# Two inputs also laid out features by tokens, their first transposes left out, and the memory's norm moved into the first attention

## The chip, the cores and the metric

The kernel runs on one core of one Trainium2 chip. The metric is device time in microseconds (us) for one execution of the whole kernel; lower is better. Before and after are compared as kernels run on the same chip.

## The reference, cut to what matters

Two deep blocks follow each other, each with two layers, on a sequence of 256 tokens of 1024 features. The part that the change touches is the start of the first layer:

```
x = x + hybrid_mixer(rms_norm(x, norm_mix[l]), ...)          # neighbourhood attention + grouped attention
x = x + memory_cross_attention(rms_norm(x, norm_mem_q[l]), rms_norm(mem, norm_mem_kv[l]), ...)
x = x + conv_ffn(rms_norm(x, norm_ffn[l]), ...)
rms_norm(a, g) = a * rsqrt(mean(a * a, features) + 1e-6) * g
```

`mem` is 256 tokens of 1024 features too. Everything is in 32-bit floats.

## The kernel before

**Engines.** Each engine has its own instruction queue, written out by hand in one function: `pe_program` (TensorE, PE in the profile), `act_program` (ScalarE, ACT), `dve_program` (VectorE, DVE), `pool_program` (GpSimd, POOL), `sp_program` (SyncE, which issues all transfers). A queue runs in order. Engines wait for one another by counters; `e.wait_ge(signal, key)` blocks the whole queue of its engine until the named step is done.

**Weights.** All weights stream through `RAW`, five buffers of 512 KB, called halves here (W0, W1, ...; `half(h)` in `sp_program`). ACT copies a half into `WH` in a rounded format (its high part), DVE subtracts and writes the rest into `WL`. `highs(key)` and `lows(key)` do so up to three halves (`AHEAD`) beyond the half that the named product uses. A half W(h) is loaded only once DVE is done with W(h-5). PE then forms each product in three matmuls: high weight by high activation, high by low, low by high. A half holds eight 128 by 128 blocks.

**Activations.** `H` and `Lw` are the high and the low parts of the activation, features on partitions and tokens along the row. `x` comes in tokens by features, so PE transposes it (`turn_x`, with the identity matrix in `CST`), ACT and DVE read the result out of PSUM with the norm's gain (`high_x`, `low_x`). The norm's per-token factor is applied later, to results: `squares` on ACT sums squares, `norm` on DVE takes the inverse root by a chain of small dependent instructions (`newton`), `RX` holds it, and `rms_over` spreads it over the partitions by PE into `RB`.

**Start of layer 0.** PE runs dummy matmuls (`occupy`), transposes the first half of x, forms the four query tiles `nq` (W0 to W3; the second half of x is transposed in between), the key tiles `nk` 0 and 1 (W4, W5), and transposes the memory (16 transposes, `memt`), whose norm factor `RM` DVE has applied token by token before. DVE gets both norms in one chain, `first_norms`, after ACT has squared x and the memory.

**First attention.** It handles heads in pairs. For a pair PE forms scores, DVE adds the bias and finds maxima (`maxima`), ACT takes exponentials (`exps`), DVE inverts the sums (`inverse`), POOL scales (`divide`), PE transposes and weighs. Between these steps each engine runs a second list of work, `others`, in a fixed number of steps (`NA_RATES`, `NA_PARTS`). In the first nine steps PE runs the eight steps k0 to k7 of the values `v` (six matmuls each, two steps per half: W6 for k0 and k1, up to W9 for k6 and k7) and the tile `nk` 2 (W10). On ACT the same steps split W9 (at v, 0), W10 (at v, 2), W11 (at v, 4) and W12 (at v, 6), on DVE likewise. ACT and DVE reach these steps behind the exponentials and maxima of the first two heads.

**Memory.** `MEMX` holds the memory features by tokens; ACT and DVE split it with the gain (`memory(k)`) for the memory keys `mk`.

Line L83 in the profile is every matmul, L86 every transpose, L92 ACT copies (weights and activations), L95 ACT functions with a sum, L98, L104, L105 and L108 arithmetic on DVE or POOL, L114 maxima, L80 every transfer issued.

## Time and profile before

| what | value |
|---|---|
| median of 3 runs | 1931.85 us (1929.71 to 1932.27) |
| the profiled execution, whole time | 1932.07 us |
| its span, first to last instruction | 1930.2 us |
| PE, busy share of the span | 99% |
| DVE, ACT, POOL, busy share | 75%, 60%, 20% |
| data read over the span | 326.89 MB, 170 GB/s |
| mean granted TensorE clock | 0.999 |

The span is what the traces show in detail; the whole time is 1.9 us more. Busy shares are means over stages with different limits. The change lies in about the first 90 us, so the rows that matter are those of that stretch. PE is said to be busy while a matmul is in flight.

### The profile page before, as it was taken

Reading aid. Unit: us, or ns where it says so; the run is one execution under the profiler, and the core shown is the slowest. Engines: PE = TensorE matmul, PEld = TensorE weight load, DVE = VectorE, ACT = ScalarE, POOL = GpSimd, SP = SyncE. Lnnn points to the kernel's source line nnn. Section 1 sums busy time; section 2 is a strip of 40 time slices with the busy share of each in tenths; the row PEclk is TensorE's granted clock in tenths of the full one; section 3 lists DMA queues with packets and bytes.
Section 4 is the critical chain, followed back from the end, with each engine's and each line's share of the span. In section 5 each row is a group of like instructions: output and inputs, shape, how many; then the busy total and the mean of one; then the engine's idle time right before and its main releaser. Section 6 shows DMA issues by size and latency. Waiting matters only on the chain.

```text
span 1930.2 us, 30337 instructions
## 1 busy us (share of the span) xinstructions
PE 1904.2 (99%) x11612; PEld 1657.2 (86%) x11612; DVE 1446.3 (75%) x2539; ACT 1160.7 (60%) x2120; POOL 391.5 (20%) x434
## 2 busy tenths in 40 slices
PE   9999999999999999999999999999999999999999
PEld 8878998887899988888987788888888897878887
DVE  5866986576698759765787878866885678887873
ACT  6666764575677546555667556555554666656552
POOL 1110122011012104420112204411440101122430
PEclk9999999999999999999999999999999999999999
DMA  8434656543445655555553356555555544345553
GB/s 296 141 107 139 196 186 237 179 135 125 141 158 198 200 182 183 188 192 171 189 167 99 110 164 198 192 189 185 192 191 190 189 152 149 101 139 181 191 191 126
DMA packets 90688, 329.92 MB, mean 171 GB/s; under 512 B 10032, under 2 KB 10416, under 8 KB 90288
## 3 DMA queue, kind: packets, MB, share of 16 engines
q1 hardware_dynamic: 90544, 327.98, 52.0%
q8 instruction: 93, 1.52, 0.3%
q14 instruction: 51, 0.42, 0.1%
HBM read 326.89 MB, written 1.05 MB: 170 GB/s over the span
## 4 chain that ended last, share of the span: by engine, by line
PE 85%; DVE 8%; ACT 4%; issue 1%; DMA 1%; SPq 0%; POOL 0%; DVEq 0%; ACTq 0%
PE PS L83 83%; DVE WL L98 3%; PE PS L86 2%; DVE TMP L108 2%; ACT TMP L95 2%; ACT WH L92 1%; DVE SM L114 1%; DMA RAW<-wts 1%; DVE X L98 0%; DVE SM L108 0%; DVE SM L98 0%; ACT M L92 0%; ACT M L95 0%; SPq L80 0%; ACT TMP L92 0%
## 5 line engine op out<-in xcount | busy, mean ns | idle before, releaser
L98 DVE TENSOR_TENSOR WL<-RAW,WH 128x1024 fp32r<-128x1024 f32 (+1 forms) x609 | 760.7, 1254 | 318.6 <-ACT WH L92 314.3
L92 ACT ACTIVATE WH<-RAW 128x1024 fp32r<-128x1024 f32 (+1 forms) x609 | 641.1, 1056 | 317.8 <-PE PS L83 312.0
L83 PE MATMUL PS<-WH,GX 128*128 128x512 f32 (+1 forms) x1632 | 525.9, 393 | 5.0 <-DVE GX L98 4.8
L83 PE MATMUL PS<-HX,WH 128*128 128x512 f32 (+1 forms) x1920 | 526.3, 344 | 3.2 <-DVE HX L108 1.5
L83 PE MATMUL PS<-GX,WH 128*128 128x256 f32 (+1 forms) x2176 | 455.9, 302 | 1.6 <-DVE WL L98 0.8
L83 PE MATMUL PS<-HX,WL 128*128 128x256 f32 x1488 | 417.8, 281 | 0.0
L83 PEld LDWEIGHTS PS<-HX,WH 128*128 128x128 f32 x1920 | 332.5, 189 | 49.9 <-DVE WL L98 2.1
L83 PEld LDWEIGHTS PS<-GX,WH 128*128 128x128 f32 x2176 | 350.9, 191 | 21.1 <-issue 1.2
L83 PEld LDWEIGHTS PS<-WH,GX 128*128 128x128 f32 x1632 | 306.1, 188 | 70.3 <-DVE WL L98 3.3
L83 PE MATMUL PS<-GX,WL 128*128 128x256 f32 x1264 | 356.8, 282 | 0.0
L83 PE MATMUL PS<-WL,GX 128*128 128x512 f32 (+1 forms) x816 | 317.1, 389 | 0.0
L98 POOL TENSOR_TENSOR TMP<-TMP,RB 128x256 f32<-128x256 f32 x176 | 205.5, 1172 | 475.3 <-DVE TMP L98 237.1
L83 PEld LDWEIGHTS PS<-HX,WL 128*128 128x128 f32 x1488 | 282.2, 190 | 0.1
L83 PEld LDWEIGHTS PS<-GX,WL 128*128 128x128 f32 x1264 | 241.4, 191 | 0.0
L92 ACT ACTIVATE TMP<-PS 128x256 f32<-128x256 f32 (+2 forms) x248 | 107.2, 433 | 209.7 <-PE PS L83 169.9
L83 PEld LDWEIGHTS PS<-WL,GX 128*128 128x128 f32 x816 | 153.9, 189 | 27.8
L83 PE MATMUL PS<-WH,HX 128*128 128x512 f32 (+1 forms) x512 | 163.5, 388 | 0.0
L105 POOL TENSOR_SCALAR TMP<-TMP,SM 128x128 f32<-128x128 f32 (+1 forms) x124 | 57.6, 478 | 415.1 <-DVE SM L120 415.1
L108 DVE SCALAR_TENSOR_TENSOR TMP<-PS,PAR,TMP 128x255 f32<-128x255 f32 (+2 forms) x244 | 116.6, 480 | 5.0
L83 PEld LDWEIGHTS PS<-WH,HX 128*128 128x128 f32 x512 | 95.3, 188 | 18.6 <-issue 0.7
L98 DVE TENSOR_TENSOR TMP<-TMP,PS 128x256 f32<-128x256 f32 x176 | 72.6, 414 | 43.6 <-ACT TMP L92 43.5
L83 PE MATMUL PS<-WL,HX 128*128 128x512 f32 (+1 forms) x256 | 98.2, 384 | 0.0
(140 smaller groups left out, 1672.2 us busy)
## 6 DMA issues: line engine op xcount, KB each, us to landing
RAW<-wts SPq DMA_DIRECT2D x607, 512.0 KB, 3.9
M<-bias SPq DMA_DIRECT2D x4, 512.0 KB, 11.0
M<-bias SPq DMA_DIRECT2D x1, 2048.0 KB, 9.6
X<-x SPq DMA_DIRECT2D x2, 512.0 KB, 5.4
TMP<-mem SPq DMA_DIRECT2D x1, 1024.0 KB, 11.7
out<-X SPq DMA_DIRECT2D x4, 256.0 KB, 3.4
CST<-cst SPq DMA_DIRECT2D x1, 714.0 KB, 9.3
RAW<-wts SPq DMA_DIRECT2D x2, 256.0 KB, 5.4
```

The source lines that it names most:

```text
L83: return Issued(self.eng and self.eng.matmul(o, l, r, start=first, stop=last, skip_group_check=share))
L86: return Issued(self.eng and self.eng.transpose(o, i, ident))
L92: return Issued(self.eng.activation(o, i, f, scale=scale))
L95: return Issued(self.eng.activation(o, i, f, bias=bias, scale=scale, accum_out=acc))
L98: return Issued(self.eng and self.eng.tensor_tensor(o, a, b, op))
L105: return Issued(self.eng.tensor_scalar(o, a, s1, s2, o0, o1))
L108: return Issued(self.eng and self.eng.scalar_tensor_tensor(out=o, in0=a, scalar=s, in1=b, op0=o0, op1=o1))
L114: return Issued(self.eng and self.eng.tensor_reduce(o, i, AX.X, ALU.max, negate=True))
```

## The change

The host passes `x` and the memory a second time, laid out features by tokens (`xt`, `memt`). `XT` takes the place of the transposed x at the start: `high_in` and `low_in` read it from SBUF. X itself is still loaded (for the squares and the residual), behind W3. `occupy(4)` and the transposes ahead of `occupy(6)` go. The first eight matmuls of half W0 run on the high weights alone, before the low ones are there. The gains come by a transfer of 16 KB that ACT issues. The memory in both layouts is loaded behind W6 and W7. ACT squares it in two parts inside `others` (behind its split of W9 and of W10), DVE takes its norm there (`memory_norm`, behind its split of W11), PE spreads the factor behind k6 of `v` (`put_over("rbm")`), DVE copies it to `RBM`, and POOL multiplies `MEMX` by it, between its `divide` steps. The first layer's bias is waited for pair by pair; the order of the first loads is another. Context and blank lines are cut from the diff.

```diff
--- before.py
+++ after.py
@@ -22,7 +22,7 @@
-C_ID, C_GAIN, C_COS, C_SIN, C_GR, C_KS, C_LC, C_CA, C_BL, C_ONE, C_HD = 0, 128, 160, 288, 416, 672, 800, 1184, 1568, 1570, 1572
+C_GAIN, C_ID, C_COS, C_SIN, C_GR, C_KS, C_LC, C_CA, C_BL, C_ONE, C_HD = 0, 32, 160, 288, 416, 672, 800, 1184, 1568, 1570, 1572
@@ -140,7 +140,7 @@
-def build(nc, x, mem, wts, wdt, bias, par, cst, gf, out):
+def build(nc, x, xt, mem, memt, wts, wdt, bias, par, cst, gf, out):
@@ -177,10 +177,11 @@
-        par_in, id_in, cst_in, mem_in = (
-            signal(n, 16) for n in ("par_in", "id_in", "cst_in", "mem_in"))
+        par_in, gain_in, cst_in, mem_in, memt_in = (
+            signal(n, 16) for n in ("par_in", "gain_in", "cst_in", "mem_in", "memt_in"))
-        first_in = signal("first_in", 16)
+        xt_in = [signal(f"xt_in{i}", 16) for i in range(2)]
+        pair_bias_in = [signal(f"pair_bias_in{i}", 16) for i in range(4)]
@@ -364,7 +365,9 @@
-        MEMT = TMP[:, 0:2048].rearrange("p (t d) -> p t d", t=2)
+        XT = TMP[:, 0:2048].rearrange("p (k s) -> p k s", k=KD)
+        MEMT = M[:, 8192:10240].rearrange("p (t d) -> p t d", t=2)
+        RBM = SQ[:, 1, :]
@@ -523,14 +526,23 @@
+                        if at[0] == 0:
+                            for i in range(4):
+                                ah, al, made_by = acts[i]
+                                e.wait_ge(ahi, made_by)
+                                e.wait_ge(hi, "first")
+                                e.mm(ps[0], WH[:, 0, i * 128:i * 128 + 128], ah, i == 0, False)
+                                e.wait_ge(alo, made_by)
+                                e.mm(ps[0], WH[:, 0, i * 128:i * 128 + 128], al, False, False)
-                            e.mm(ps[n], wh, ah, i == 0, False)
-                            e.mm(ps[n], wh, al, False, False)
+                            if at[0] >= 4:
+                                e.mm(ps[n], wh, ah, i == 0, False)
+                                e.mm(ps[n], wh, al, False, False)
@@ -704,26 +716,15 @@
-                    occupy(4)
-                    e.wait_ge(id_in, 0)
-                    turn_x(("mix", 0), 0, lambda c, t: (x_in[c], 0))
-                    fm_four([("nq", 0, m) for m in range(4)], mix, ("mix", 0), lambda c, t: (x_in[c], 0))
-                    e.wait_ge(cst_in, 0)
+                    fm_four([("nq", 0, m) for m in range(4)], mix, None, None)
+                if L == 0:
+                    e.wait_ge(cst_in, 0)
-                if L == 0:
-                    for k in range(0, KD, 2):
-                        ps = take(("memt", k // 2), WHOLE)
-                        for i in range(4):
-                            t, f = i % 2, k + i // 2
-                            e.wait_ge(made, ("mem", t))
-                            m = e.turn(ps[:, i * 128:i * 128 + 128], MEMT[:, t, f * 128:f * 128 + 128], ident)
-                        m.then_inc(turned, ("memt", k // 2))
@@ -741,7 +742,11 @@
-                    yield from tm_wide(("v", L), mix, 512, WT + STB)
+                    for i, _ in enumerate(tm_wide(("v", L), mix, 512, WT + STB)):
+                        if L == 0 and i == 6:
+                            e.wait_ge(small, "rm")
+                            put_over("rbm", [RM[:, t:t + 1].to_broadcast([128, 128]) for t in range(2)], WT + STB)
+                        yield
@@ -1169,40 +1174,38 @@
+                    def high_in(k):
+                        e.wait_ge(xt_in[k // 4], 0)
+                        e.act(ACT.Copy, H(0, k), XT[:, k, :], scale=col(P_MIX + k)).then_inc(ahi, (("mix", 0), k))
-                        high_x(("mix", 0), k, col(P_MIX + k), 0)
-                        if k == 1:
-                            e.wait_ge(first_in, 0)
-                            e.act(ACT.Copy, WH[:, 0, 0:512], RAW[:, 0, 0:512]).then_inc(hi, "first")
+                        high_in(k)
+                    e.act(ACT.Copy, WH[:, 0, 0:512], RAW[:, 0, 0:512]).then_inc(hi, "first")
+                    for k in range(4, 6):
+                        high_in(k)
+                    for k in range(6, 8):
+                        high_in(k)
+                    highs_to(3)
-                    highs_to(2)
-                    for k in range(4, 8):
-                        high_x(("mix", 0), k, col(P_MIX + k), 0)
-                    e.wait_ge(mem_in, 0)
-                    for t in range(2):
-                        for c in range(2):
-                            e.wait_ge(squared)
-                            e.act(ACT.Square, junk(c), MEMT[:, t, c * 512:c * 512 + 512],
-                                  acc=SS[:, 8 + 2 * t + c:9 + 2 * t + c]).then_inc(squared, ("mem", c, t))
-                if L == 0:
-                    for k in range(0, KD, 2):
-                        e.wait_ge(turned, ("memt", k // 2))
-                        e.act(ACT.Copy, MEMX[:, k:k + 2, :].rearrange("p k s -> p (k s)"),
-                              bank(("memt", k // 2))[:, :]).then_inc(aout, ("memt", k // 2))
-                e.wait_ge(par_in, 0)
+                def memory_squares(t):
+                    e.wait_ge(mem_in, 0)
+                    for c in range(2):
+                        e.wait_ge(squared)
+                        e.act(ACT.Square, junk(c), MEMT[:, t, c * 512:c * 512 + 512],
+                              acc=SS[:, 8 + 2 * t + c:9 + 2 * t + c]).then_inc(squared, ("mem", c, t))
@@ -1241,12 +1244,16 @@
+                    if L == 0:
+                        e.wait_ge(scaled, ("memx", k // 2))
+                        if L == 0 and i in (1, 2):
+                            memory_squares(i - 1)
@@ -1351,6 +1358,7 @@
+                e.wait_ge(par_in, 0)
@@ -1586,9 +1594,10 @@
+            e.dma(CST[:, 0:C_ID], cst[:, 0:C_ID]).then_inc(gain_in, 0)
-            e.wait_ge(id_in, 0)
+            e.wait_ge(gain_in, 0)
@@ -1668,20 +1677,11 @@
-            def first_norms():
+            def memory_norm():
-                e.wait_ge(small)
-                e.tt(smc(0, 2), SS[:, 0:3:2], SS[:, 1:4:2], ALU.add).then_inc(small)
-                e.tt(smc(2, 2), SS[:, 8:11:2], SS[:, 9:12:2], ALU.add).then_inc(small)
-                e.wait_ge(small)
-                e.ts(smc(0, 4), smc(0, 4), 1.0 / 1024, EPS, ALU.mult, ALU.add).then_inc(small)
-                y = newton(4)
-                e.copy(RX, y[:, 0:2]).then_inc(small, ("rx", ("mix", 0)))
-                e.copy(RM, y[:, 2:4]).then_inc(small)
-                e.stt(RX2, y[:, 0:2], 1.0 / 64, y[:, 0:2], ALU.mult, ALU.mult).then_inc(small)
-                e.ts(SCN, y[:, 0:2], 0.125, None, ALU.mult).then_inc(small, ("scn", 0))
-                e.wait_ge(small)
+                mean_square(8)
+                e.copy(RM, newton(2)).then_inc(small, "rm")
@@ -1772,7 +1772,9 @@
-                        if a[0] == "na":
+                        if a == ("na", 0):
+                            e.wait_ge(pair_bias_in[j // 2], 0)
+                        elif a[0] == "na":
@@ -1826,22 +1828,23 @@
+                    def low_in(k):
+                        e.wait_ge(ahi, (("mix", 0), k))
+                        e.stt(Lw(0, k), XT[:, k, :], gain(k), H(0, k).bitcast(F32), ALU.mult, ALU.subtract).then_inc(
+                            alo, (("mix", 0), k))
-                        low_x(("mix", 0), k, gain(k), 0)
-                        if k in (1, 3):
-                            o = k // 2 * 512
-                            e.wait_ge(hi, 0 if o else "first")
-                            e.tt(WL[:, 0, o:o + 512], RAW[:, 0, o:o + 512], WH[:, 0, o:o + 512].bitcast(F32),
-                                 ALU.subtract).then_inc(lo, 0 if o else "first")
-                            e.half = 1
-                    lows_to(2)
+                        low_in(k)
+                    for o in (0, 512):
+                        e.wait_ge(hi, 0 if o else "first")
+                        e.tt(WL[:, 0, o:o + 512], RAW[:, 0, o:o + 512], WH[:, 0, o:o + 512].bitcast(F32),
+                             ALU.subtract).then_inc(lo, 0 if o else "first")
+                    e.half = 1
+                    lows_to(1)
-                        low_x(("mix", 0), k, gain(k), 0)
-                    lows_to(4)
-                    first_norms()
-                    for t in range(2):
-                        lows_to(5 + t)
-                        e.ts(MEMT[:, t, :], MEMT[:, t, :], RM[:, t:t + 1], None, ALU.mult).then_inc(made, ("mem", t))
+                        low_in(k)
+                    lows_to(3)
+                    norm(("mix", 0))
@@ -1860,9 +1863,6 @@
-                if L == 0:
-                    e.wait_ge(turned, ("memt", 3))
@@ -1927,6 +1927,11 @@
+                        if L == 0 and i == 4:
+                            memory_norm()
+                        if L == 0 and i == 7:
+                            e.wait_ge(spread, "rbm")
+                            e.copy(RBM, bank("rbm")[:, 0:S]).then_inc(dout, "rbm")
@@ -2395,7 +2400,7 @@
-            e.wait_ge(id_in, 0)
+            e.wait_ge(gain_in, 0)
@@ -2429,9 +2434,9 @@
-            def divide(a, n, widths):
-                for j in range(n):
+            def divide(a, n, widths, first=0):
+                for j in range(first, n):
@@ -2445,7 +2450,18 @@
-                divide(("na", L), 8, [256, 256])
+                if L == 0:
+                    divide(("na", 0), 2, [256, 256])
+                    e.wait_ge(memt_in, 0)
+                    e.wait_ge(dout, "rbm")
+                    for q in range(4):
+                        x = MEMX[:, 2 * q:2 * q + 2, :]
+                        e.tt(x, x, RBM.unsqueeze(1).to_broadcast([128, 2, S]), ALU.mult).then_inc(scaled, ("memx", q))
+                        if q == 1:
+                            divide(("na", 0), 4, [256, 256], 2)
+                    divide(("na", 0), 8, [256, 256], 4)
+                else:
+                    divide(("na", L), 8, [256, 256])
@@ -2501,23 +2517,26 @@
-            e.dma(X[:, :, 0:512], x[:, :, 0:512]).then_inc(x_in[0], 0)
-            e.dma(CST[:, 0:C_COS], cst[:, 0:C_COS]).then_inc(id_in, 0)
-            e.dma(RAW[:, 0, 0:512], wts[0, :, 0:512]).then_inc(first_in, 0)
-            e.dma(RAW[:, 0, 512:1024], wts[0, :, 512:1024]).then_inc(raw[0], 0)
-            e.dma(X[:, :, 512:1024], x[:, :, 512:1024]).then_inc(x_in[1], 0)
-            half(1)
-            half(2)
-            e.dma(PAR[:, P_CW:P_N], par[:, P_CW:P_N]).then_inc(par_in, 0)
-            e.dma(CST[:, C_COS:C_N], cst[:, C_COS:C_N]).then_inc(cst_in, 0)
-            half(3)
-            e.dma(MEMT, mem).then_inc(mem_in, 0)
+            e.dma(XT[:, 0:4, :], xt[:, 0:4, :]).then_inc(xt_in[0], 0)
+            half(0)
+            e.dma(XT[:, 4:8, :], xt[:, 4:8, :]).then_inc(xt_in[1], 0)
+            for h in range(1, 4):
+                half(h)
+            for c in range(2):
+                e.dma(X[:, :, c * 512:c * 512 + 512], x[:, :, c * 512:c * 512 + 512]).then_inc(x_in[c], 0)
+            e.dma(CST[:, C_ID:C_N], cst[:, C_ID:C_N]).then_inc(cst_in, 0)
-                if h < RAWS + 4:
-                    q = 2 * (h - RAWS)
-                    e.dma(BIAS[:, q:q + 2, :], bias[0, :, q:q + 2, :]).then_inc(bias_in, 0)
+                if h == RAWS + 1:
+                    e.dma(MEMT, mem).then_inc(mem_in, 0)
+                if h == RAWS + 2:
+                    e.dma(MEMX, memt).then_inc(memt_in, 0)
+                if h == RAWS + 4:
+                    e.dma(PAR[:, P_CW:P_N], par[:, P_CW:P_N]).then_inc(par_in, 0)
+                if h in (RAWS, RAWS + 3, RAWS + 5, RAWS + 6):
+                    q = (RAWS, RAWS + 3, RAWS + 5, RAWS + 6).index(h)
+                    e.dma(BIAS[:, 2 * q:2 * q + 2, :], bias[0, :, 2 * q:2 * q + 2, :]).then_inc(pair_bias_in[q], 0)
@@ -2696,11 +2715,14 @@
-    cst[:, C_GAIN:C_COS] = par[:, 0:P_CW]
+    cst[:, C_GAIN:C_ID] = par[:, 0:P_CW]
-    return {"x": tm(d["x"]), "mem": tm(d["mem"]), "wts": weights(d), "wdt": np.ascontiguousarray(wdt),
+    def fm(a):
+        return np.ascontiguousarray(a.reshape(256, 8, 128).transpose(2, 1, 0))
+    return {"x": tm(d["x"]), "xt": fm(d["x"]), "mem": tm(d["mem"]), "memt": fm(d["mem"]), "wts": weights(d), "wdt": np.ascontiguousarray(wdt),
```

## Rows read from the trace of the kernel before

**Rows 1.** The page: busy time and share of each engine, instructions.
```profile
PE 1904.2 (99%) x11612; PEld 1657.2 (86%) x11612; DVE 1446.3 (75%) x2539; ACT 1160.7 (60%) x2120; POOL 391.5 (20%) x434
```

**Rows 2.** Busy time by stretch: PE, PEld, DVE, ACT, POOL, granted clock, DMA share, GB/s.
```profile
5.00:9.00 4.00, 3.85 (x20) 3.59 (x20) 1.67 (x4) 2.44 (x6) 0.00 (x0) 1.00 0.91 272
...
18.00:25.00 7.00, 7.00 (x59) 7.00 (x59) 4.30 (x12) 5.29 (x13) 0.00 (x0) 1.00 1.03 408
25.00:33.20 8.20, 7.07 (x60) 6.60 (x59) 7.85 (x20) 5.17 (x10) 0.00 (x0) 1.00 1.00 381
33.20:48.00 14.80, 14.80 (x80) 12.57 (x80) 9.83 (x15) 9.16 (x17) 1.87 (x4) 1.00 0.60 177
```

**Rows 3.** Timeline of PE: start, time, line, tiles, count, and idle before with releaser.
```profile
1.22 3.78 PE L83 MATMUL PS<-SQ 128*128 128x256 f32 x8 [1.22 <-DVE SQ L123]
...
12.11 1.04 PE L86 MATMUL PS<-CST,X 128*128 128x128 f32 x8
...
28.28 0.47 PE L83 MATMUL PS<-HX,WH 128*128 128x256 f32 x2 [1.13 <-DVE WL L98]
...
31.23 1.91 PE L86 MATMUL PS<-CST,TMP 128*128 128x128 f32 x16
...
34.16 0.50 PE L83 MATMUL PS<-WH,HX 128*128 128x512 f32 x1
...
45.18 0.40 PE L83 MATMUL PS<-HX,WH 128*128 128x256 f32 x2
```

**Rows 4.** Timeline of ACT: a square of the memory, and weight splits.
```profile
20.84 0.62 ACT L95 ACTIVATE TMP<-TMP 128x512 f32<-128x512 f32 x1
...
29.28 1.06 ACT L92 ACTIVATE WH<-RAW 128x1024 fp32r<-128x1024 f32 x1 [1.50 <-DMA RAW<-wts]
...
38.44 2.95 ACT L92 ACTIVATE WH<-RAW 128x1024 fp32r<-128x1024 f32 x3
```

**Rows 5.** Timeline of DVE: the norm's first and last step, splits, key tile, first maxima.
```profile
23.85 0.23 DVE L98 TENSOR_TENSOR SM<-SS 128x2 f32<-128x2 f32 x2 [1.66 <-ACT TMP L95]
...
26.71 0.16 DVE L104 TENSOR_SCALAR SM<-SM 128x2 f32<-128x2 f32 x1
...
32.45 1.22 DVE L98 TENSOR_TENSOR WL<-RAW,WH 128x1024 fp32r<-128x1024 f32 x1
33.58 0.42 DVE L98 TENSOR_TENSOR M<-PS,RB 128x256 f32<-128x256 f32 x1
34.30 0.88 DVE L108 SCALAR_TENSOR_TENSOR TMP<-PS,SM,M 128x256 f32<-128x256 f32 x2 [0.31 <-issue]
...
39.52 3.59 DVE L98 TENSOR_TENSOR WL<-RAW,WH 128x1024 fp32r<-128x1024 f32 x3 [0.78 <-ACT WH L92]
```

**Rows 6.** Transfers issued in 0 to 30 us: count, KB each, median us to landing.
```profile
RAW<-wts SPq DMA_DIRECT2D x11, 512.0 KB, 9.3
...
X<-x SPq DMA_DIRECT2D x2, 512.0 KB, 5.4
TMP<-mem SPq DMA_DIRECT2D x1, 1024.0 KB, 11.7
...
PAR<-par SPq DMA_DIRECT2D x1, 352.0 KB, 8.3
```

**Rows 7.** PE in four stretches: busy, granted clock, DMA share, GB/s.
```profile
1702.00:1704.00 2.00, 2.00 (x11) 0.69 0.73 250
1704.00:1706.00 2.00, 2.00 (x8) 0.50 0.00 0
1706.00:1708.00 2.00, 2.00 (x14) 0.95 0.54 180
16.40:17.90 1.50, 0.00 (x1) 1.00 1.00 410
```

**Rows 8.** POOL: a group by form (count, busy, mean ns), and one timeline row.
```profile
L98 POOL TENSOR_TENSOR M<-M,RB 128x512 f32<-128x512 f32 x8 | 15.9, 2021 | 138.1 <-DVE RB L111 138.1
```
```profile
52.57 0.94 POOL L105 TENSOR_SCALAR TMP<-TMP,SM 128x256 f32<-128x256 f32 x2 [12.80 <-DVE SM L120]
```

## The prediction

> **What bounds the kernel now.** I read the page first: PE is busy for 99% of the span [rows 1]. So a change counts only where it moves work on PE or makes PE wait. Then the first 48 us by stretches: from 18 to 33 us the transfers run at 408 and 381 GB/s with their engines full, and only from 33.2 us on is PE busy all the time (14.80 of 14.80 us) with the transfers at 177 GB/s [rows 2]. The reader is to see two regimes: up to 33 us the weights arrive as fast as they can and PE has gaps, behind it PE alone sets the pace. The timelines name the gap and the handover. ACT sits idle for 1.50 us until W8 has landed at 29.28 [rows 4]; DVE then gets to the key tile (33.58) and to the first maxima (34.30) [rows 5]; PE runs the values from 34.16 and has them done at 45.18 [rows 3], that is 11.0 us for eight steps, 1.38 us each.
>
> **What is removed from PE.** The first 8 transposes of x lie ahead of the first weights. The 8 at 12.11 take 1.04 us, the 16 of the memory 1.91 us [rows 3]: 2.95 us of PE work. But up to W8 PE follows the loads: the wait at 28.28 is 1.13 us for a weight [rows 3]. The 2.95 us are a gain only if what comes behind them comes earlier too.
>
> **What is added to the loads.** Ahead of W8 the new order has x a second time (1024 KB) and the memory a second time (1024 KB), and it moves behind W8 the parameters (352 KB) and two bias pairs (1024 KB); constants and the rest come out equal [rows 6]. The balance is +672 KB, 0.69 MB, and at 408 GB/s [rows 2] that is 1.7 us: W8 lands at about 29.3 + 1.7 = 31.0 [rows 4]. The other end: from 5 to 9 us the loads ran at 272 GB/s with engines 0.91 busy [rows 2]; if that came from short rows or small transfers, which the new order has fewer of, (408 - 272) x 4 us = 0.54 MB, or 1.3 us, come back, and W8 lands at 29.7. I can't tell from the trace which; I take 31.0, because the weights are touched first in the same place.
>
> **When the first maxima can start (call it M).** In both queues DVE splits W8 ahead of the key tile 1 and of the maxima. From the landing: ACT's split and its handover 1.1 us, DVE's split 1.1 (32.45 to 33.58), the key tile 0.4 and a step between [rows 4, 5]: 2.7 us. M = 33.7, against 34.3 before; the other end is 32.4. So the start of the attention gains 0.6 us (up to 1.9), not 3. PE itself gets to the values at about 30.5, since it has no transposes left and waits only for key tile 0, behind the split of W7.
>
> **The new wait.** PE must not go on behind k6 until DVE has the memory's factor. I follow the queues from M, with the distances of the old trace. ACT starts W9 at M + 4.1 (38.44 - 34.30) and took 2.95 us for W9 to W11 [rows 4, 5]. The new queue puts two squares behind W9 and two behind W10. A square takes 0.62 us and with its sum read out four took 3.0 us, from 20.84 to the norm at 23.85 [rows 4, 5]. So W11's high part is done at M + 4.1 + 2.95 + 3.0 = M + 10.1. DVE's split of it ends at M + 11.3. Behind it `memory_norm` has 14 dependent small instructions; the old norm had 18 in 3.0 us, of which a dependent one every 0.2 us [rows 5]: 2.8 us. The factor is there at M + 14.1, the spread (2 transposes) adds 0.3, and k7 starts at M + 14.4.
> PE is there much earlier. k6 needs the low part of W9, which DVE has at M + 5.2 + 1.2 = M + 6.4 (39.52 - 34.30 [rows 5]), and takes 1.4: PE stands idle from M + 7.8 to M + 14.1, 6.3 us. Queued behind that wait on PE are k7, the key tile 2, the scores of the second pair and all else, so ACT, DVE and POOL wait for it in turn. The length of this idle time doesn't hang on M.
> Before, k7 began at 45.18 - 1.38 = 43.8 [rows 3] = M + 9.5 with the old M. The delay is therefore 14.4 - 9.5 = 4.9 us, less what M gains: 4.9 - 0.6 = **4.3 us**; with the fast loads 4.9 - 1.9 = 3.0 us. All of the removed work is in these figures already. Behind it nothing gives the time back: up to the end of that stretch PE was busy without a gap [rows 2], so it stays behind by the same amount.
>
> **The clock.** PE's clock falls to its lower level when it has little to do: late in the kernel, behind 16 matmuls of one column each, the granted clock was 0.69, 0.50 and 0.95 in three stretches of 2 us [rows 7], so 0.62 + 1.00 + 0.10 = 1.7 us of work were lost. The dummies at the start show the lower level too, 3.78 us for 8, 0.47 each [rows 3]. An idle time of 1.5 us left the clock up (16.40 to 17.90 [rows 7]); one of 6.3 us isn't there. The bounds are 0 and about 2.0 us (half of the 3.9 us that the start spent at the lower level). I take 1.7, as the idle time is much nearer to a standstill than that stretch was.
> The Trainium skill (TensorE: Matmul & The Clock Gate, section Part 1: The HAM clock gate) says that the array falls to 1.2 GHz when it has been idle and returns to 2.4 GHz only under sustained work. By that rule the loss comes with near certainty; the trace agrees as far as the stretch at 1704 us goes, and the sum above stands without the rule.
>
> **What else moves, at nothing.** POOL multiplies `MEMX` in 4 parts of 2.0 us each (the nearest group, same shape [rows 8]), the first two ahead of `divide` 2, the others behind `divide` 3. Cover: POOL was idle for 12.80 us before `divide` 2 [rows 8], and PE's delay moves that too. Two parts, 4.0 us, start at about M + 15.8 and are done by M + 20, when `divide` 2 is wanted at about M + 23 (before, 52.57 [rows 8] came 7.4 us behind the values' end at 45.18 [rows 3]; they now end at M + 15.8). If the cover failed, PE's probability transposes would be late by up to 2 us. ACT loses four copies of the memory out of PSUM (they followed the transposes); they lay in its idle time. SP issues two transfers more for x and one for the memory and waits with the later halves for DVE as before; W9 to W12 with what is loaded between them are 4.0 MB, 9.9 us at 408 GB/s, so they land by about 41, each ahead of ACT's place for it. The parameters come later, but are wanted only at the feed-forward part.
>
> **Sum.** 1932.07 (the profiled execution's whole time, 0.2 above the median of the runs) + 4.3 + 1.7 = 1938.1, as a median about **1937.8 us**, slower by 0.3%.
>
> **Rivals.**
> 1. *The wait without the clock.* Idle for 6.3 us, and the clock stays up, as it did over 1.5 us. Time: 1931.9 + 4.3 = 1936.2, with fast loads 1934.9. Against it: the late stretches [rows 7].
> 2. *The wait isn't there or is short (the other side).* If ACT and DVE had the factor by M + 7.8, k7 would start at M + 8.1 instead of M + 9.5: 1.4 us from the transposes, with M's gain 2.0 us, with fast loads 3.3. Time: 1928.6 to 1929.9. It decides where the factor comes earlier than PE's k6 by 6.3 us less than I count; against it is that the squares and the norm stand in the queues behind the splits of W10 and W11, which can't start before the first exponentials. A partial form (squares cheaper, splits closer together) gives about no change.
> 3. *POOL becomes the bound.* If its multiplications take 3 us instead of 2 beside a busy DVE, or the keys' activations come late, `mk` 0 waits too: 2 to 3 us more, 1940 to 1941. For it: some POOL rows vary; against it: the idle time above.
>
> **Chances and range.** Forecast (wait and clock, with slow or fast loads: 1936 to 1939) 0.50; rival 1 0.26; rival 2 with its partial forms 0.17; rival 3 0.07. The range takes in the fast loads under rival 1 and most of the partial forms, and rival 3's lower part: 1930.5 to 1940.5. This kernel's runs can tell a change of about 0.2%, 3.9 us, from none. Slower by more than that (above 1935.7): the forecast, half of rival 1 and rival 3, with the fast loads taken off, 0.63. Faster by more than that (below 1928.0): only rival 2 with more than I count, 0.05. Within it: 0.32.
>
> **What the changed profile would show.** PE idle for about 6 us before a transpose of the memory's factor at 47 to 48 us, released by DVE's small arithmetic; the granted clock at its lower level for some 3 us behind it; W8 landing at 29 to 31; the first maxima at 32 to 34; the values done at about 49 to 50 instead of 45.2; POOL's four multiplications before `divide` 4 with no PE wait on them. I am wrong if PE's idle time at that place is under 3 us, if the first maxima come before 31 us, or if the delay at 50 us is regained by 120 us.

## The result, and the profile after

| kernel | median | runs | ratio to before, 95% interval |
|---|---|---|---|
| before | 1931.99 us | 10, 1929.71 to 1932.40 | |
| after | 1936.51 us | 10, 1936.18 to 1937.55 | 1.0029 [1.0021, 1.0037] |

The change costs 4.5 us, 0.3%. The profiled execution took 1936.36 us, with a span of 1934.6 us. The forecast was 1937.8 us. The runs of the kernel before lie in two groups, near 1930.2 and near 1932.2 us; the median and the profiled execution are of the upper one.

First the page of the kernel after, busy time and share of each engine with the count of its instructions (it answers to [rows 1]):

```profile
PE 1900.0 (98%) x11574; PEld 1650.4 (85%) x11574; DVE 1448.0 (75%) x2550; ACT 1157.8 (60%) x2116; POOL 397.3 (21%) x438
```

PE has 4.2 us less to do than in [rows 1], yet the span is 4.4 us longer. So PE's idle time grew by 8.6 us, from 26.0 (1930.2 - 1904.2) to 34.6. The timeline of PE for the first 96 us says where (start, time, line, operation, tiles, count; in brackets the idle time before and what ended it; `...` stands for rows left out). It answers to [rows 3].

```profile
1.22 5.49 PE L83 MATMUL PS<-SQ 128*128 128x256 f32 x12 [1.22 <-DVE SQ L123]
...
30.05 1.13 PE L83 MATMUL PS<-M 64*128 64x256 f32 x8 [1.57 <-DVE M L98]
31.12 0.50 PE L83 MATMUL PS<-WH,HX 128*128 128x512 f32 x1
...
41.01 0.40 PE L83 MATMUL PS<-WH,HX 128*128 128x512 f32 x1
46.93 0.69 PE L86 MATMUL PS<-CST,SM 128*128 128x128 f32 x2 [5.53 <-DVE SM L111]
47.27 0.78 PE L83 MATMUL PS<-WH,HX 128*128 128x512 f32 x1
...
54.50 0.66 PE L86 MATMUL PS<-CST,TMP 128*128 128x128 f32 x4
...
95.96 1.25 PE L86 MATMUL PS<-CST,TMP 128*128 128x128 f32 x10
```

Both groups of transposes are gone, and PE starts the values at 31.12 instead of 34.16. Then comes the new wait: 5.53 us between the end of k6 (41.01 + 0.40) and the spread of the memory's factor, ended by DVE's last small instruction of `memory_norm`. The last two rows are marks that both kernels have: the transposes of the second pair, and the first ones of the grouped attention. Before they came at 49.20 and 90.76, so the delay is 5.3 us and then 5.2 us.

ACT and DVE show the queue that makes the factor (timelines, as in [rows 4] and [rows 5]):

```profile
30.60 1.06 ACT L92 ACTIVATE WH<-RAW 128x1024 fp32r<-128x1024 f32 x1 [2.74 <-DMA RAW<-wts]
...
37.29 1.04 ACT L92 ACTIVATE WH<-RAW 128x1024 fp32r<-128x1024 f32 x1
38.24 0.62 ACT L95 ACTIVATE TMP<-M 128x512 f32<-128x512 f32 x1
...
39.61 1.04 ACT L92 ACTIVATE WH<-RAW 128x1024 fp32r<-128x1024 f32 x1
40.56 0.62 ACT L95 ACTIVATE TMP<-M 128x512 f32<-128x512 f32 x1
...
41.93 1.99 ACT L92 ACTIVATE WH<-RAW 128x1024 fp32r<-128x1024 f32 x2
```

```profile
33.17 0.86 DVE L108 SCALAR_TENSOR_TENSOR TMP<-PS,SM,M 128x256 f32<-128x256 f32 x2
...
38.37 1.32 DVE L98 TENSOR_TENSOR WL<-RAW,WH 128x1024 fp32r<-128x1024 f32 x1 [0.78 <-ACT WH L92]
...
43.00 1.22 DVE L98 TENSOR_TENSOR WL<-RAW,WH 128x1024 fp32r<-128x1024 f32 x1 [1.09 <-ACT WH L92]
44.15 0.15 DVE L98 TENSOR_TENSOR SM<-SS 128x2 f32<-128x2 f32 x1
...
46.71 0.17 DVE L111 COPY SM<-SM 128x2 f32<-128x2 f32 x1
```

W8 lands at 30.60, 1.3 us later than in [rows 4], and the first maxima start at 33.17 (called M, as in the prediction), 1.13 us earlier than in [rows 5]. Squares and splits alternate on ACT; DVE splits W11 from 43.00 and runs the norm's chain from 44.15 to 46.88.

The stretches (PE, PEld, DVE, ACT, POOL, granted clock, DMA share, GB/s) give the loads and the clock. The first answers to the first of [rows 2], the next to its third.

```profile
5.00:9.00 4.00, 2.19 (x8) 1.31 (x8) 2.27 (x5) 2.86 (x6) 0.00 (x0) 1.00 0.99 357
25.00:33.20 8.20, 6.63 (x47) 5.78 (x46) 3.83 (x7) 2.12 (x2) 0.00 (x0) 1.00 1.02 409
...
44.00:45.00 1.00, 0.00 (x0) 0.00 (x0) 0.86 (x6) 0.00 (x0) 0.00 (x0) 0.64 0.69 234
...
46.00:48.00 2.00, 1.07 (x4) 0.98 (x5) 1.86 (x7) 0.00 (x0) 0.00 (x0) 0.50 0.56 174
48.00:50.00 2.00, 2.00 (x7) 1.52 (x6) 0.34 (x2) 0.69 (x1) 1.51 (x2) 0.50 0.40 131
50.00:51.00 1.00, 1.00 (x6) 1.00 (x5) 0.00 (x0) 0.79 (x2) 1.00 (x1) 0.50 0.76 246
51.00:52.00 1.00, 1.00 (x10) 1.00 (x9) 0.12 (x1) 0.85 (x1) 0.01 (x1) 0.95 0.15 61
```

The clock falls to its lower level inside the wait, at 44.3 (0.64 in a stretch of 1 us: 0.28 at the upper level, 0.72 at the lower), and comes back at 51.1. PE works from 46.93 on, so 4.2 us of work run at half speed; half of that, 2.1 us, is lost.

### The profile page after: what moved, and what is told of

Read it like the earlier page. It is cut to its first block, busy times and chain, and to the rows that moved or that the text cites. A ratio compares the mean times of both kernels' runs of the same rounds, so it can differ in the third digit from the quotient of the medians.

```text
span 1934.6 us, 30275 instructions
## 1 busy us (share of the span) xinstructions
PE 1900.0 (98%) x11574; PEld 1650.4 (85%) x11574; DVE 1448.0 (75%) x2550; ACT 1157.8 (60%) x2116; POOL 397.3 (21%) x438
## 4 chain that ended last, share of the span: by engine, by line
PE 84%; DVE 9%; ACT 4%; issue 1%; DMA 1%; POOL 0%; SPq 0%; DVEq 0%; ACTq 0%
PE PS L83 82%; DVE WL L98 3%; PE PS L86 2%; DVE TMP L108 2%; ACT WH L92 2%; ACT TMP L95 2%; DVE SM L114 1%; DMA RAW<-wts 1%; DVE X L98 0%; DVE SM L108 0%; DVE SM L98 0%; ACT M L92 0%; ACT M L95 0%; ACT TMP L92 0%; DVE TMP L98 0%
```

## The experiments

Each was timed beside the kernel before, whose median was 1932.0 us again. "Pair 2" and "grouped" are the two marks named above, and "last matmul" is the start of PE's last instruction; these three columns and the wait are read from the profiled execution, whose whole time is the last column. The profiled execution lies up to 1.2 us below the median of all the runs, so a shift at a mark is followed through these columns, and the medians are given beside it.

| kernel | median (range), us | ratio, 95% interval | PE's wait for the factor | pair 2 | grouped | last matmul | whole time |
|---|---|---|---|---|---|---|---|
| before | 1931.99 (1929.71 to 1932.40) | | no such wait | 49.20 | 90.76 | 1925.97 | 1932.07 |
| after | 1936.51 (1936.18 to 1937.55) | 1.0029 [1.0021, 1.0037] | 5.53 | 54.50 | 95.96 | 1930.58 | 1936.36 |
| 1, no wait | 1930.77 (1930.11 to 1932.24) | 0.9996 [0.9987, 1.0005] | none | 46.56 | 89.48 | 1924.32 | 1930.11 |
| 2, dummies in the wait | 1935.08 (1933.33 to 1935.20) | 1.0017 [1.0008, 1.0026] | 0.79, behind dummies | 52.37 | 93.84 | 1928.64 | 1934.42 |
| 3, second memory load later | 1934.65 (1933.74 to 1935.80) | 1.0017 [1.0008, 1.0026] | 3.12 | 51.72 | 93.20 | 1927.96 | 1933.74 |
| 4, norm earlier | 1930.56 (1929.81 to 1930.69) | 0.9994 [0.9985, 1.0002] | 0.98 | 47.84 | 89.31 | 1924.06 | 1929.85 |
| 5, loads behind W8, norm split up | 1928.74 (1928.02 to 1930.47) | 0.9988 [0.9979, 0.9997] | none | 44.75 | 87.42 | 1922.25 | 1928.04 |
| 6, x part alone | 1933.34 (1931.86 to 1934.93) | 1.0008 [1.0000, 1.0017] | no such wait | 49.57 | 91.03 | 1925.87 | 1932.10 |
| 7, as 5, loads as after | 1931.69 (1930.67 to 1931.82) | 0.9999 [0.9991, 1.0008] | none | 47.26 | 90.08 | 1924.91 | 1930.73 |

The theory was: the loss is PE's wait for a factor that stands too far back in the queues of ACT and DVE, plus the clock that falls in it. The rivals were that the loads of the second copies cost it, or the taken-over start of x.

**1. Take away what is waited for.**

```diff
-                            e.wait_ge(small, "rm")
-                            put_over("rbm", [RM[:, t:t + 1].to_broadcast([128, 128]) for t in range(2)], WT + STB)
+                            put_over("rbm", [RX[:, t:t + 1].to_broadcast([128, 128]) for t in range(2)], WT + STB)
...
+                    e.wait_ge(squared)
                     values_out(("v", L), V1, 0, ("rx", ("mix", L)))
```

> The changed kernel, but TensorE spreads x's norm factor RX (there since 21 us) where it spread the memory's RM, so it has nothing to wait for; VectorE still works out RM, unused, and the memory is multiplied by the wrong factor. ScalarE waits for its own last square before it copies the values. Theory (the wait for the factor and the clock behind it): the idle 5.5 us and about 2.1 us of half clock go, 1936.5 - 7.6 = 1928.9, with up to 1 us lost again where the low part of W10 is late, so 1929 to 1930. Rival (the longer loads or the moved work on GpSimd set the time): within 1 us of 1936.5. Rival (the wait alone, the clock costs nothing): 1931.

Measured: 1930.77 us, 5.7 less than after. In PE's timeline of this kernel the spread no longer waits, but PE meets another wait in the same stretch:

```profile
40.92 0.38 PE L86 MATMUL PS<-CST,SM 128*128 128x128 f32 x2
...
54.75 1.08 PE L83 MATMUL PS<-TMP,M 128*64 128x256 f32 x8 [1.36 <-ACT TMP L92]
```

Pair 2 comes 7.9 us earlier than after, close to wait and clock together (5.5 + 2.1 = 7.6; its maxima also start 0.3 us earlier, at 32.83). At the mark of the grouped attention it is 6.5 us (89.48 against 95.96): 1.36 us went into the new wait for ACT. From there on the distance between the two traces stays, with 6.3 us at the last matmul and in the whole time. So the wait and what follows from it are more than the whole loss. Without the wait the median is 1.2 us below that of the kernel before, which its interval doesn't tell from none.

**2. Keep PE at work in the wait.** Eleven dummy matmuls (each counts twice in the trace) stand ahead of the wait; `put_over` is written out behind them, which the cut of the edit leaves out.

```diff
+                            ps = take("rbm", WT + STB)
+                            for _ in range(11):
+                                e.mm(ps[:, 0:256], SQ[:, 0, 0:128], SQ[:, 0, :], True, True)
                             e.wait_ge(small, "rm")
```

> The changed kernel, with 11 dummy matmuls (22 records of 0.23 us, 5.0 us) in the place where TensorE waits for the memory's factor; the wait stays as long. Theory: only the clock's part goes, 1936.5 - 2.1 = 1934.4, and the granted clock stays at 1.00 from 44 to 51 us. Rival (the half clock behind the wait is hidden by work on VectorE): 1936.5 and the delay at 54 us unchanged.

Measured: 1935.08 us, 1.4 less than after. PE's timeline and the stretches around the wait:

```profile
46.68 0.43 PE L86 MATMUL PS<-CST,SM 128*128 128x128 f32 x2 [0.79 <-DVE SM L111]
```

```profile
46.00:48.00 2.00, 1.32 (x7) 1.15 (x8) 1.90 (x6) 0.16 (x1) 0.00 (x0) 1.00 0.44 150
48.00:50.00 2.00, 2.00 (x17) 1.92 (x16) 0.08 (x1) 2.00 (x3) 1.76 (x2) 1.00 0.51 172
```

The factor comes at the same time (46.68 against 46.93), the clock stays at 1.00, and PE does 17 instructions from 48 to 50 us where after did 7. Pair 2 and the grouped mark are both 2.1 us earlier, as the lost work says, and the last matmul and the whole time 1.9 us. The medians differ by less, 1.4 us, since the profiled execution lies 0.7 us below this kernel's median. The rest of the delay, 3.1 us at the grouped mark (93.84 against 90.76 before), is the wait itself, less what M gains.

**3. Put the second memory load behind W9.**

```diff
-                if h == RAWS + 2:
-                    e.dma(MEMX, memt).then_inc(memt_in, 0)
                 if h == RAWS + 4:
+                    e.dma(MEMX, memt).then_inc(memt_in, 0)
```

> The changed kernel, with the 1024 KB of the memory in features by tokens loaded behind W9 and not behind W7. Theory (the first maxima hang on W8's landing, all behind them keeps its distance): W8 lands 1.05 MB / 0.41 MB per us = 2.6 us sooner, the first maxima come at about 30.6 instead of 33.2, and the wait for the factor ends 2.6 us sooner too, as long as before: 1933.9. Rival (TensorE's own queue or the chain before sets the maxima): the maxima come less than 1 us sooner, 1935.5 to 1936.5.

Measured: 1934.65 us, 1.9 less than after. W8 was there at 28.42, 2.2 us sooner, but the first maxima at 32.25 only 0.9 sooner. W7 landed at 27.14, and from its split (28.23) up to the key tile 1 DVE had work without a gap; then it waited 0.5 us while PE's scores ran at the lower clock. PE's timeline and the stretches show a second surprise:

```profile
30.40 1.81 PE L83 MATMUL PS<-M 64*128 64x256 f32 x8 [1.96 <-DVE M L98]
...
46.02 0.43 PE L86 MATMUL PS<-CST,SM 128*128 128x128 f32 x2 [3.12 <-DVE SM L111]
```

```profile
30.00:32.00 2.00, 1.60 (x8) 1.10 (x8) 1.72 (x3) 0.00 (x0) 0.00 (x0) 0.68 0.96 391
32.00:34.00 2.00, 2.00 (x6) 1.49 (x5) 1.72 (x4) 0.12 (x1) 0.00 (x0) 0.50 1.05 418
```

The clock fell here behind an idle time of 1.96 us, and stayed up over the later 3.12 us (1.00 from 44 to 48). The slow matmuls lie ahead of the later wait of 3.12 us, so it can have taken up what they lost. The gain at the grouped mark is 2.8 us (93.20 against 95.96): 0.9 us is the factor that came sooner (46.02 against 46.93), and most of the rest is that the clock didn't fall inside the wait, where it costs 2.1 us. That second part wasn't expected and doesn't show a cost of the loads. Of the expected gain in M a third came; the loads are a part of the cost, but not the main one.

**4. Make the factor earlier.** The squares go ahead of ACT's split of W8, the norm behind DVE's split of W9; the spread stays behind k6.

```diff
                 highs(("nk", L, 0))
+                if L == 0:
+                    memory_squares(0)
+                    memory_squares(1)
                 highs(("nk", L, 1))
...
-                        if L == 0 and i in (1, 2):
-                            memory_squares(i - 1)
...
-                        if L == 0 and i == 4:
+                        if L == 0 and i == 1:
                             memory_norm()
```

> The changed kernel, with the four squares of the memory on ScalarE ahead of its split of W8 (it is idle there from 27.9 to 30.6 us) and the memory's norm on VectorE behind the split of W9 instead of W11; the spread stays behind k6. Theory: the factor is there at 9.3 us behind the first maxima instead of 13.7, TensorE waits 1.5 us instead of 5.5 and keeps its clock: 1936.5 - 4.0 - 2.1 = 1930.4, with 0.3 us lost to the split of W8: 1930 to 1931. Rival (the moved work costs wherever it lies): above 1934.

Measured: 1930.56 us, as expected. In the kernel after, ACT was idle for 2.74 us ahead of its split of W8, and the four squares fit there: the split of W8 starts at 30.37 instead of 30.60. PE's wait shrinks, by its timeline:

```profile
42.15 0.43 PE L86 MATMUL PS<-CST,SM 128*128 128x128 f32 x2 [0.98 <-DVE SM L111]
```

This computes all that the reference does and brings back 6.0 us by the medians and 6.5 at the last matmul and in the whole time, about as much as experiment 1. It is the cleanest evidence for the theory: no load and no transpose was touched, only the places of the squares and of the norm in two queues.

**6. The x part alone.** x comes features by tokens; the memory is squared, normed and transposed as before the change, its one load ahead of W4 (the edit puts back what the change took out of the memory's path; the cut shows the loads only).

```diff
+            e.dma(MEMT, mem).then_inc(mem_in, 0)
             half(4)
...
-                if h == RAWS + 1:
-                    e.dma(MEMT, mem).then_inc(mem_in, 0)
-                if h == RAWS + 2:
-                    e.dma(MEMX, memt).then_inc(memt_in, 0)
```

> One part of the change alone: x by features from memory and the new order at the start, but the memory is squared, normed and transposed as before the change (its one load stands ahead of W4). Theory (the loss is all in the memory part): no wait for the factor and no load of the second memory; TensorE has its 16 transposes of the memory (1.9 us) as before; W8 lands at about 28.4, so the first maxima gain 1 us on the kernel before: 1930 to 1931.5. Rival (the second load of x costs what the transposes gave, or more): 1932 to 1934.

Measured: 1933.34 us, the rival's value (1932 to 1934), not the 1930 to 1931.5 of the theory. PE's timeline of this kernel:

```profile
26.34 0.40 PE L86 MATMUL PS<-CST,SM 128*128 128x128 f32 x2 [1.40 <-DVE SM L108]
27.72 0.50 PE L83 MATMUL PS<-HX,WH 128*128 128x256 f32 x2 [0.97 <-DVE WL L98]
...
30.69 1.91 PE L86 MATMUL PS<-CST,M 128*128 128x128 f32 x16
...
33.44 1.14 PE L83 MATMUL PS<-M 64*128 64x256 f32 x8 [0.84 <-ACT M L92]
```

The transposes of x are gone, and PE waits for weights and for DVE instead, and ahead of the scores for ACT's copies of the memory. The scores start at 33.44, against 33.10 before, so nothing came earlier. By the medians the memory part makes 3.2 of the 4.5 us (1936.51 - 1933.34), and the x part's 1.3 is at the edge of what can be told from none. The traces give the x part less: 0.3 us at the grouped mark (91.03 against 90.76) and nothing at the last matmul, while the kernel after is 4.9 and 4.7 us behind this one.

**7 and 5. A better place for both.** Experiment 7 puts the squares behind ACT's split of W8, the norm behind DVE's split of W10 and the spread behind the key tile 2. Experiment 5 is the same, with the memory loaded behind W8 and W9. The new places of the squares and of DVE's copy to `RBM` are left out of the cut.

```diff
                     for m in range(2, 4):
                         fm_tile(("nk", L, m), mix, WT + STB)
+                        if L == 0 and m == 2:
+                            e.wait_ge(small, "rm")
+                            put_over("rbm", [RM[:, t:t + 1].to_broadcast([128, 128]) for t in range(2)], WT + STB)
...
-                        if L == 0 and i == 4:
+                        if L == 0 and i == 2:
                             memory_norm()
...
# in 5 only
-                if h == RAWS + 1:
+                if h == RAWS + 3:
                     e.dma(MEMT, mem).then_inc(mem_in, 0)
-                if h == RAWS + 2:
-                    e.dma(MEMX, memt).then_inc(memt_in, 0)
                 if h == RAWS + 4:
+                    e.dma(MEMX, memt).then_inc(memt_in, 0)
```

> As the kernel above, but with the load order of the changed kernel: only the squares, the norm and the spread lie elsewhere. Theory: against the kernel with the earlier norm (1930.6) the last 1.0 us of TensorE's wait for the factor goes: 1929.6, the clock stays up. Rival (GpSimd's multiplication of the memory comes too late for the scaling of the second pair, as the spread is 3 us later): no gain, 1930.5 or more.

> The changed kernel with the memory's squares behind ScalarE's split of W8, its norm behind VectorE's split of W10, TensorE's spread behind the key tile 2 (so nobody waits for it), and the memory loaded behind W8 and W9 instead of behind W6 and W7. Theory (what is left once the wait is gone is the landing of W7 and W8): both land about 2.6 and 5 us sooner, TensorE runs on without a gap to the scores, the first maxima come at 29.5 instead of 33, 1926 to 1927. Rival (loads are not the bound at this place): as the next kernel of this call with the old load order, 1929.6.

Measured: 7 took 1931.69 us, a miss; it was to be a microsecond better than 4 and is a microsecond worse. PE's timeline of 7:

```profile
45.88 0.38 PE L86 MATMUL PS<-CST,SM 128*128 128x128 f32 x2
...
52.30 0.39 PE L83 MATMUL PS<-WH,HX 128*128 128x256 f32 x1 [1.09 <-DVE M L98]
```

The wait for the factor is gone, and one of 1.09 us behind it, for DVE's read of a tile, took its place. Its first maxima also came 0.6 us later than in 4 (33.56 against 32.92), as W8 landed later, at 31.00. At the grouped mark it is 0.8 us behind 4. Experiment 5 took 1928.74 us, 3.3 less than before and 7.8 less than after: the only version whose interval lies below the kernel before. Its expectation was 1926 to 1927, so it is a miss too, though on the right side. PE's timeline of 5:

```profile
43.38 0.38 PE L86 MATMUL PS<-CST,SM 128*128 128x128 f32 x2
...
44.75 0.66 PE L86 MATMUL PS<-CST,TMP 128*128 128x128 f32 x4
...
49.66 0.39 PE L83 MATMUL PS<-WH,HX 128*128 128x256 f32 x1 [0.94 <-DVE M L98]
```

ACT splits W8 from 25.48 on, and the first maxima start at 29.62, which is 3.9 us ahead of 7 and close to the 29.5 of the expectation. Of these 3.9 us 2.5 reach pair 2 (44.75 against 47.26): from 22.24 to 49.66 us PE's timeline has no wait, so PE alone sets the pace there, and the expectation had let the whole shift through. The medians of 5 and 7 differ by 3.0 us, the grouped marks by 2.7. So the loads ahead of W8 are worth about 3 us once the wait for the factor is gone. Against the kernel before, 5 differs both in its transposes and in what is loaded ahead of W8, and no run tells how much of the 3.3 us each of them makes.

## Why the prediction was right in direction and mechanism, and where its terms were off

- **W8 and the loads.** Forecast 31.0, with 29.7 for fast loads; it was 30.60. From 5 to 9 us the loads ran at 357 GB/s where [rows 2] had 272: (357 - 272) x 4 us = 0.34 MB, 0.8 us at 408 GB/s, more than half of the 1.3 us that the prediction left open. Experiment 3 shows that the second load of the memory lies ahead of W8: with it moved, W8 landed 2.2 us sooner.
- **M, the first maxima.** Forecast 33.7, measured 33.17, from W8's landing and 2.57 us behind it (forecast 2.7). The gain over before is 1.13 us, not 0.6.
- **The factor.** Forecast at M + 14.1, measured at 46.88 = M + 13.7. ACT began W9 at M + 4.12 (forecast 4.1), and W11's high part was done at about M + 9.8 (forecast 10.1). The DVE chain took 2.7 us (forecast 2.8).
- **PE's wait.** Forecast 6.3 us, measured 5.53, since k6 ended at 41.40 = M + 8.2 and not at M + 7.8, and the factor came 0.4 earlier. k7 started at M + 14.1 (forecast 14.4).
- **The clock.** Forecast 1.7 us lost, measured 2.1 from the granted clock and 2.1 at both marks of experiment 2. That the size came out near is partly luck. The 1.7 us was the work that PE lost in the late stretch of [rows 7], but that fall of the clock cost only 0.2 us of time there (below); and in the kernel after the clock stayed low for 6.8 us, of which PE stood idle for 2.65. What the prediction had right is that behind this wait everything hangs on PE. Rival 1, a wait without the clock, is out. The page "TensorE: Matmul & The Clock Gate" of the Trainium skill (Part 1: The HAM clock gate) has the array return to 2.4 GHz only under sustained work; the trace agrees: PE was at work again from 46.93, and the clock rose at 51.1.
- **The delay.** The forecast sum was 4.3 + 1.7 = 6.0 us. By the measured terms it is 6.0 - 0.5 (M) - 0.4 (factor) + 0.4 (clock) = 5.5, and the mark says 5.3.
- **"Behind it nothing gives the time back".** This step held up to 0.6 us. The delay was 5.3 us at pair 2, 5.2 at the grouped attention and 4.6 at the last matmul; the sign of being wrong, that it is regained by 120 us, didn't come. The 0.6 us isn't slack that took up the delay. From the grouped mark to the last matmul the kernel after takes 1834.62 us and all the experiments take 1834.75 to 1834.84, whether they come 3.3 us ahead of the kernel before or 3.1 behind it; only the kernel before takes longer, 1835.21. So the changed kernels keep their distances to 0.2 us over 1835 us, and it is the profiled execution of the kernel before that lost 0.4 to 0.6 us there.
- **From 6.0 to 4.5.** The terms miss 0.5 us in all, the mark is 0.2 or 0.3 below their sum, the way to the last matmul takes 0.6, and its end another 0.3 (4.3 in the whole times of the profiled executions; the medians say 4.5). Against the lower group of the kernel before, near 1930.2, the loss would be 6.3 us. So how near the forecast came depends, by up to 2 us, on which of the two groups it is measured against.
- **POOL.** Forecast four parts of 2.0 us with no wait on them. No PE wait names them; the first two took 1.26 us each, the others 2.2 (below). Rival 3, a later `mk` 0, is out: the delay doesn't grow behind pair 2.
- **Rival 2**, the short wait, did not happen, but experiment 4 built it: 1930.56 us, where the rival had 1928.6 to 1929.9. It put the time 0.7 to 2 us too low; 0.98 us of the wait was still left there, and M did not gain the 1.9 us of the rival's lower end.

**Still open.** What sets the two groups of the kernel before, 2 us apart, was not found. Its profiled execution has a stretch at the lower clock late in the kernel [rows 7], which the trace after has not. It isn't the reason: from the 16 matmuls of one column to the next spread of a factor PE takes 9.70 us at the lower clock and 9.50 at the upper, by the timelines of PE, of before and then of after:

```profile
1700.68 1.95 PE L83 MATMUL PS<-CST,TMP 128*128 128x1 f32 x16
...
1710.38 0.43 PE L86 MATMUL PS<-CST,SM 128*128 128x128 f32 x2
```

```profile
1705.35 1.95 PE L83 MATMUL PS<-CST,TMP 128*128 128x1 f32 x16
...
1714.85 0.43 PE L86 MATMUL PS<-CST,SM 128*128 128x128 f32 x2
```

Of the 0.4 to 0.6 us that the kernel before lost behind the grouped mark this is 0.2; the rest is open. Nor was the start tried by itself: why the weights W0 to W5 aren't worked off sooner without the transposes of x is seen in experiment 6 only as waits for DVE.

## What to carry to other kernels

Work taken off the busiest engine is a gain only up to the next thing that arrives late: PE reached the values 3.0 us earlier without the transposes, but W8 came 1.3 us later and the first maxima started only 1.1 us earlier. When a small result is moved into running queues, follow its chain through each engine from a common mark, and place the consumer where the producer is done by then; here the same instructions, a few places earlier, made 6 us. A wait of several microseconds on TensorE can cost its clock too, and what a slow stretch costs depends on who waits for TensorE in it: 2.1 us here, 0.2 us in the late stretch. A shift found at one mark should be followed to the end within the same two traces, before the gap between the marks and the medians is explained by the kernel.

## What the runs showed of the hardware

**The clock doesn't follow the length of one idle time.** In the trace of experiment 3 it fell behind 1.96 us of idle and held over 3.12 us; in [rows 7] it held over 1.5 us. At the start of the kernel, with the same code there, it fell between 8 and 10 us in the traces of experiments 1, 4, 5 and 7 and held in those of 2, 3 and of the kernel after. The stretches of experiment 4:

```profile
8.00:10.00 2.00, 1.53 (x8) 1.56 (x9) 1.29 (x2) 1.76 (x4) 0.00 (x0) 0.67 1.02 418
10.00:12.00 2.00, 2.00 (x11) 2.00 (x11) 0.65 (x1) 1.74 (x3) 0.00 (x0) 0.50 1.01 407
```

**A fall of the clock can cost next to nothing.** In [rows 7] PE lost 1.7 us of work and the stretch became 0.2 us longer. The traces of experiments 1 and 7 show it again, with a fall at 1098 us that the others have not: from the 16 one-column matmuls to the next spread they take 9.69 us (1095.94 to 1105.63) and 9.72 us, the kernel before 9.51. There PE has other waits to shorten: in the kernel before one of 0.19 us and one of 0.68 us, both for DVE, which experiment 1 doesn't have.

**A POOL multiplication beside a quiet and beside a busy DVE.** The four parts of the memory, same shape, by POOL's timeline of the kernel after and by the stretches that they cover:

```profile
48.49 2.52 POOL L98 TENSOR_TENSOR M<-M,SQ 128x512 f32<-128x512 f32 x2 [9.87 <-DVE SQ L111]
...
60.01 4.47 POOL L98 TENSOR_TENSOR M<-M,SQ 128x512 f32<-128x512 f32 x2
```

```profile
48.49:51.01 2.52, 2.52 (x9) 2.13 (x9) 0.00 (x0) 1.49 (x3) 2.52 (x2) 0.50 0.59 189
60.01:64.48 4.47, 4.47 (x38) 3.43 (x37) 4.34 (x6) 3.76 (x7) 4.47 (x3) 1.00 0.39 121
```

1.26 us each while DVE does nothing, 2.2 us each while DVE is busy for 4.34 of 4.47 us. The page "GPSIMD Engine Reference" of the Trainium skill (1. Specifications) says that POOL's interfaces to SBUF are shared with VectorE, with contention beside DVE instructions that have two inputs in SBUF, among others. These rows agree: DVE's splits in the slower stretch read `RAW` and `WH`. No experiment varied it alone.

**A small transfer at the start.** The gains' 16 KB, issued by ACT, took 5.1 us to land beside the first loads, by the list of transfers that the kernel after issues in 0 to 30 us (KB, us to landing). No run shows what it would take alone.

```profile
CST<-cst ACTq DMA_DIRECT2D x1, 16.0 KB, 5.1
```
